# TensorE's program for sixteen HGRN heads: a loop over pairs of heads against straight code

## The edit

TensorE's call of the shared `loop` helper is replaced by a loop of the Python that writes the kernel. It emits the bodies of all eight pairs one after the other, in the same order and with the same instructions; head numbers and semaphore values are constants in them now. ScalarE, VectorE and SyncE keep their loops.

```diff
@@ -1126,7 +1126,9 @@
             project_forget(0, 0, w)
             project_rest(0, 0, w)
             weights_free(0, 0)
-            loop(pe, body)
+            for i in range(HEADS // 2):
+                body(i, 0, i == 0)
+                body(i, 1, False, i == HEADS // 2 - 1)
             pe.wait_ge(st, HEADS * 7)
             square_sum(HEADS // 2 - 1, 1)
```

## The program it belongs to

```python
def hgrn2_chunk_scan(q, k, v, b):
    def step(S, xs):
        qc, kc, vc, bc = xs
        diff = bc[:, :, :, None, :] - bc[:, :, None, :, :]
        diff = jnp.where(causal[None, None, :, :, None], diff, -jnp.inf)
        A = jnp.einsum('bhtd,bhsd,bhtsd->bhts', qc, kc, jnp.exp(diff))
        o = (jnp.einsum('bhts,bhsv->bhtv', A, vc)
             + jnp.einsum('bhtd,bhdv->bhtv', qc * jnp.exp(bc), S))
        b_last = bc[:, :, -1:, :]
        S = (jnp.exp(b_last[:, :, 0, :])[..., None] * S
             + jnp.einsum('bhsd,bhsv->bhdv', kc * jnp.exp(b_last - bc), vc))
        return S, o
...
def hgrn2_mixer(h, w_in, lb, norm_g, w_out):
...
    u = h @ w_in
    q, fz, i, gate = jnp.split(u, 4, axis=-1)
...
    log_f = jnp.logaddexp(jnp.log(lbf), jnp.log1p(-lbf) + jax.nn.log_sigmoid(fz))
    k = (1.0 - lbf) * jax.nn.sigmoid(-fz)
...
    bc = jnp.cumsum(lfc, axis=3)
    o = hgrn2_chunk_scan(qc, kc, vc, bc)
...
    o = o * lax.rsqrt(jnp.mean(o * o, axis=-1, keepdims=True) + EPS)
```

## Where the time went without the edit

| | |
|---|---|
| time, median of 3 runs | 4301.23 us (4298.37 to 4303.84) |
| the profiled execution, its own time | 4299.68 us |
| span of the profile | 4297.7 us |
| TensorE busy in the span | 3824.5 us (89%) |
| VectorE busy | 1717.6 us (40%) |
| ScalarE busy | 788.6 us (18%) |
| instructions executed | 50703 |
| mean granted TensorE clock | 0.937 |
| instruction queue | 174 packets, 2.85 MB |

### Profiler output for the unedited kernel

How to read it: one execution, slowest core, us unless ns; L and a number is a source line. 1 busy time by engine, 2 the same in 40 slices (tenths; PEclk the granted TensorE clock), 3 DMA queues, 4 the chain that set the end, 5 groups by cost and what they waited for, 6 DMA issues and landing times. The chain is left out here.

```text
span 4297.7 us, 50703 instructions
## 1 busy us (share of the span) xinstructions
PE 3824.5 (89%) x22070; PEld 2416.3 (56%) x22070; DVE 1717.6 (40%) x2256; ACT 788.6 (18%) x1046; POOL 145.6 (3%) x168
## 2 busy tenths in 40 slices
PE   6999999899999999989969975399997939999996
PEld 3444488445666666667854442298885424444442
DVE  4324400324776666670030875756554160000001
ACT  2000000212444434440020025111011100000001
POOL 0000000000000000000000000201110000000000
PEclk9999999999999999999989996599998959999998
DMA  3011111200000000002121102401101045877876
GB/s 129 30 49 49 39 59 40 79 35 30 30 31 31 30 30 26 21 21 79 40 93 39 39 20 74 138 22 38 39 20 70 35 165 228 317 310 304 328 288 223
DMA packets 83421, 393.79 MB, mean 92 GB/s; under 512 B 17936, under 2 KB 45840, under 8 KB 64656
## 3 DMA queue, kind: packets, MB, share of 16 engines
q1 hardware_dynamic: 78608, 373.91, 22.7%
q0 software_dynamic: 4608, 16.78, 1.5%
HBM read 344.00 MB, written 46.66 MB: 91 GB/s over the span
## 5 line engine op out<-in xcount | busy, mean ns | idle before, releaser
L931 PE MATMUL ps<-sb_ht,sb_ring 128*128 128x512 f32 x1664 | 733.0, 601 | 26.3 <-issue 20.1
L931 PEld LDWEIGHTS ps<-sb_ht,sb_ring 128*128 128x128 f32 x1664 | 319.8, 193 | 426.4 <-issue 426.4
L619 PE MATMUL ps<-sb_ring,sb_zt 128*128 128x256 f32 x2048 | 448.5, 383 | 11.6 <-PEq L154 9.8
L2524 PE MATMUL ps<-sb_zt,sb_scr 128*128 128x512 f32 x1024 | 442.4, 593 | 1.1 <-ACT sb_scr L2588 1.1
L619 PEld LDWEIGHTS ps<-sb_ring,sb_zt 128*128 128x128 f32 x2048 | 392.7, 192 | 68.4 <-issue 15.5
L2524 PEld LDWEIGHTS ps<-sb_zt,sb_scr 128*128 128x128 f32 x1024 | 194.9, 190 | 245.3 <-issue 244.0
L633 DVE TENSOR_TENSOR sb_scr<-ps,sb_scr 128x256 f32<-128x256 f32 (+1 forms) x80 | 38.3, 478 | 530.3 <-PE ps L619 485.9
L2524 PE MATMUL ps<-sb_ring,sb_scr 128*128 128x512 f32 x512 | 227.0, 597 | 13.0 <-ACT sb_scr L2575 7.0
L1034 PEld LDWEIGHTS ps<-sb_ring,sb_ht 128*128 128x128 f32 x2048 | 231.2, 192 | 7.6 <-issue 7.6
L1034 PE MATMUL ps<-sb_ring,sb_ht 128*128 128x128 f32 x2048 | 231.3, 275 | 0.0
L2614 DVE TENSOR_SCALAR sb_scr<-ps,sb_par 128x1024 f32<-128x1024 f32 x16 | 20.5, 1284 | 453.7 <-PE ps L2524 453.7
(11 more groups left out here) (381 smaller groups left out, 5083.9 us busy)
## 6 DMA issues: line engine op xcount, KB each, us to landing
sb_ring<-in_expert_gate SPq DMA_DIRECT2D x32, 2048.0 KB, 14.6
sb_zt<-in_expert_up SPq DMA_DIRECT2D x32, 2048.0 KB, 17.9
sb_zt<-in_expert_down SPq DMA_DIRECT2D x32, 2048.0 KB, 8.1
sb_ring<-in_hgrn_heads SPq DMA_DIRECT2D x16, 1536.0 KB, 6.6
sb_ring<-in_pool_in SPq DMA_DIRECT2D x8, 2048.0 KB, 8.4
sb_zt<-rwkv_operands SPq DMA_DIRECT2D x16, 768.0 KB, 5.1
sb_ring<-in_mix_in SPq DMA_DIRECT2D x5, 2048.0 KB, 8.2
sb_scr<-in_x SPq DMA_DIRECT2D x16, 512.0 KB, 7.4
```

What stands on the lines that cost most here:

```text
L619: last = nc.tensor.matmul(bank(M, u % 8)[:, 0:cols], lhsT=zt[:, k, t * P:(t + 1) * P], rhs=w[:, k, :], start=k == 0, stop=k == kt - 1)
L931: last = nc.tensor.matmul(M.ps[:, unit, half * 512:(half + 1) * 512], lhsT=w[:, k, cols], rhs=M.ht[:, k, half * 512:(half + 1) * 512], sta ...
L2524: last = nc.tensor.matmul(M.ps[:, unit, j * 512:(j + 1) * 512], lhsT=lhs[:, k, :], rhs=ww[:, k, :], start=k == 0, stop=k == KD - 1)
```

## Measured

New time over old: 0.9929, so faster.

With TensorE's program written out the kernel takes 4272.99 us (median of 4 runs, 4261.47 to 4276.32) against 4301.57 us before on the same chip. The ratio is 0.9929, with a 95% interval of 0.991 to 0.9949: 28.6 us less.

A forecast was written before the change was run, and what follows sets the result against it. The prediction took TensorE to set the pace in the stage of the HGRN heads. Savings of 20 us idle time and 11 us clock, less 3 us fetching, gave 28 us: 4273 us, with a range of 4262 to 4291 us.

The forecast's parts named there:

- Idle time at the jumps: HGRN heads stage, ahead of the first forget matmul: five jump gaps of 4.0 us each, 20.1 us in all, go.
- The clock behind the gaps: HGRN heads stage: lowered clock after each of five gaps costs about 2.2 us, so 11 us more are saved.
- New stalls of straight code: Newly written-out heads, at the score matmuls: fetching code that is never repeated costs 3 us in all.
- The way to a slower kernel: Score matmuls fetched too slowly, 3 us in each of fourteen heads: 11 us more, 4312 us; chance of slower 0.04.
- Slack of the other engines: HGRN heads: VectorE and ScalarE keep their jumps, have over 30 us of slack a trip, should not become the limit.
- the saving reaches the end: The heads stage ends on TensorE's outputs and later stages wait for it, so the full 28 us arrive.

## Afterwards

### Why the prediction was right, and where one term of it was not

The main cause of the measured gain is that TensorE's five jumps back, in a stage where TensorE sets the pace, each left it idle for about 4.0 us and then at a lower clock for some microseconds. Straight code has no such jump. Putting five gaps of 4.2 us back into the straight code, by a wait for GpSimd and without any jump, gave 4304.41 us. On the same chip the kernel before took 4303.9 us, and straight code for TensorE, ScalarE and VectorE 4272.0 us; the change alone took 4272.99 us on another chip, where the kernel before took 4301.57.

**Idle time at the jumps: forecast 20 us, confirmed.** TensorE waited 20.1 us in five waits for "issue" ahead of the first forget matmul of a trip, and none of this is left. The forecast took the gaps for TensorE's own jumps and the fetch behind them, and had only their number to go by, five gaps in six trips. The runs showed the first part. With a loop that jumps back twice in place of five times, still with registers, two gaps of 3.0 us were left and the kernel took 4276.74 us. With the programs of ScalarE and VectorE written out and TensorE's left in its loop, the five gaps summed to 20.6 us and the kernel took 4304.85 us.

The trace also records the jumps themselves, as branches of TensorE's sequencer. The first line is the kernel before (the shortest, the median and the longest of the six branches, in ns), the second the kernel with two jumps, the third a short loop over experts much later in the kernel before, with some 113 matmuls in a trip in place of 850:

```profile
L1000 PEldq COMPARE_BRANCH  x6: 83/4704/5020, 1253.9 to 1844.6; - x6
L1131 PEldq COMPARE_BRANCH  x3: 83/3807/3831, 1364.2 to 1818.7; - x3
L2561 PEldq COMPARE_BRANCH  x14: 76/208/240, 3662.3 to 4235.9; - x14
```

The last branch of each loop does not jump, and is the short one (83, 83 and 76 ns). The five that jump take 4.6 to 5.0 us, a little more than TensorE's gap, since TensorE still has matmuls queued when the jump begins. The jumps back of ScalarE and VectorE in the same stage take at most 45 and 69 ns. What the long ones wait for is read from the instruction queue (packets of 16 KB, in the stretches 1254.4 to 1257.2 us of the kernel before and 1365.0 to 1367.8 us of the one with two jumps):

```profile
q8 instruction: 2, 0.03, 7.6%
...
q8 instruction: 1, 0.02, 2.8%
```

Within 0.6 us of the beginning of each of the five gaps two packets start, and one packet at the beginning of each of the two gaps of 3.0 us. In a whole trip of the expert loop (3750 to 3795 us) there is none. So the long jumps go with fetching, but no run varied the fetching by itself. The Trainium skill's page "Runtime: NRT & Kernel Launch", section "Instruction fetch mechanics", says that a taken branch to code outside the two pages held at the time forces a fetch of the target before the engine goes on. The traces agree. The Trainium skill's page "Advanced Engine Details and Errata", section "Control Flow Timing", gives a compare-and-branch, which these are, about 108 ns. The branches of this kernel that do not jump took 76 and 83 ns and the jumps of the short loop 208 to 240 ns, so of 4.6 to 5.0 us the branch itself can hardly be the cost.

**The clock behind the gaps: forecast 11 us, nearly right.** Before, the five heads with a jump took 61.5 to 63.5 us, where an undisturbed head takes 55.75. That is 32.9 us, of which 20.1 are idle time, so 12.8 us are left, nearly all of it the clock. The 5.6 us at 0.50 that the forecast showed were the slowest of the five places: behind the other gaps the clock over as long a stretch was 0.70 to 0.74 three times and 0.51 once. Its 2.2 us for each gap came from the length of the trips, and so did not suffer from it; measured were 2.6 us. That idle time is the cause, and not the jump or the fetch, was shown by making TensorE wait for GpSimd five times in the straight code: the granted clock was 0.50 (1.2 GHz) right behind the gap of 4.2 us at 1616 us, for 6 us, and the five gaps cost 13.3 us beyond their idle time. After the change the clock is 1.00 from 1143 to 1481.7 us, where three pairs of heads run, and the mean forget matmul is 593 ns instead of 601.

**New stalls of straight code: forecast 3 us, measured 8.9 us.** This is the term that was too small. The forecast took it from one stall of 1.5 us, seen in the part that was already written out. The changed kernel has five such waits, of 0.9 to 2.6 us, all ahead of 64-column score matmuls and 169 to 172 us apart. The longest, 2.6 us up to 1135 us, is the old one in code that did not change; four are new. It was followed by this (first column the stretch, the granted clock third from the end), with the third row behind the stall that ends at 1475.7 us for comparison:

```profile
1135.30:1138.30 3.00, 2.98 (x35) 2.86 (x35) 0.43 (x1) 1.15 (x2) 0.00 (x0) 0.62 0.03 5
1138.30:1141.30 3.00, 2.84 (x20) 2.65 (x20) 1.43 (x5) 0.10 (x1) 0.00 (x0) 0.81 0.00 0
1475.70:1478.70 3.00, 2.72 (x34) 2.47 (x35) 0.78 (x3) 1.26 (x2) 0.00 (x0) 1.00 0.02 5
```

Idle time and clock together make the heads concerned 11.2 us longer than undisturbed ones, against 2.3 us before. The Trainium skill's page "Runtime: NRT & Kernel Launch", section "Instruction fetch mechanics", says that in straight code the cost of passing from one block to the next is mostly hidden. If that is what these stalls are, the measured 0.9 to 2.6 us each are not hidden here, and the measurement decides. They stand in the densest run of instructions, a score matmul starting on average every 28 ns, with no engine to wait for. And the instruction queue ties them to fetching: a packet starts near each of the five, between 1.5 us before it begins and 0.3 us after, and each ends 2.2 to 2.4 us after its packet started, however long it is. No run varied the place of that code, so why these five places stall and the score matmuls of the other heads do not is open.

**The way to a slower kernel** was that straight code would stall for 3 us in each of fourteen heads, 42 us against a gain of 31. It stalled in four heads more than before, and all stalls together rose from 1.5 to 8.5 us as the waits count them. The mechanism exists, at a sixth of that price.

**Slack of the other engines: confirmed within the scatter.** With VectorE and ScalarE written out as well the kernel took 4272.0 us, against 4272.99 us with TensorE's program alone written out. In a pair of 111.7 us VectorE is busy for 80.5 us and ScalarE for 48.1 us.

**The sum.** The forecast was 28 us: 20 and 11, less 3. The traces show 24.0 us in the stage: 20.1 and 12.8, less 8.9. The medians of the runs differ by 28.6 us. The near agreement of 28 and 28.6 is partly luck: the 4.6 us between 24.0 and 28.6 come from no term of the forecast. That the saving reaches the end is borne out by the spans, which differ by 23.4 us. The profiled execution of the changed kernel was the slowest of its four, whose times spread by 15 us.

### What to carry to other kernels

In the trace, count the "issue" gaps of the engine that sets the pace, compare their number with the trips of its loop, and look up how long its jumps back are recorded: 4.6 to 5.0 us here for a body of two heads, but 0.2 us for the short expert loop, where writing out has little to give. Each gap of TensorE can cost clock on top of its idle time (20.1 us idle and 12.8 us behind the gaps with five jumps, 6.0 and 2.2 us with two). Only TensorE's program had to be written out, since doing the same to ScalarE and VectorE alone gave 4304.85 us against 4303.9. It need not be written out in full either: twice as long a loop body, with two jumps in place of five, took 4276.74 us and so gained nearly all of it.

### What the runs showed that was not expected

- A jump back has no fixed price. It left TensorE idle for 3.8 to 4.3 us with a body of two heads and for 3.0 us with a body of four. The longer gaps had two packets of the instruction queue at their beginning, the shorter ones one. Why a jump asks for one or for two is open.
- The loop with the longer body had one score stall (1.2 us) where straight code has five (8.5 us). From the first norm matmul (line 1093) of the first head to that of the last its stage is 1.1 us shorter than that of the straight code (823.1 against 824.2 us), although it has 6.0 us of gaps.
- The first score stall stands in code that is the same in every kernel here, and yet it took 1.2 to 1.7 us with a loop on TensorE and 2.2 to 2.7 us without one.
- Two gaps of the same 3.0 us left the clock in different states: 0.72 and 0.71 in the next two stretches of 3 us behind one, 1.00 behind the other. Behind gaps of 3.8 to 4.3 us there was always some time at the lower level.
